# Multiplying P by the inverse sum on GpSimd in the last ten attention units of an encoder layer

**Profiler page.** One profiled execution on the slowest core, in us unless ns is written; L12 is line 12 of the kernel. 1 busy time (PEld: TensorE's weight loads), 2 busy tenths in 40 slices (PEclk: granted clock), 3 DMA queues, 4 the chain that ended last, 5 costly groups with the idle time before them and its releaser, 6 DMA issues.

```text
span 2010.8 us, 31760 instructions; the slowest of 8 cores (2004.8 to 2010.8 us)
## 1 busy us (share of the span) xinstructions
PE 1936.3 (96%) x10020; PEld 933.3 (46%) x10020; DVE 1297.8 (65%) x1871; ACT 924.8 (46%) x1745; POOL 252.2 (13%) x313
## 2 busy tenths in 40 slices
PE   4999999999999999999998999998999999999998
PEld 3554555455444555544443444444444444444443
DVE  3446656655644564659997888887575575566563
ACT  3341443243101111138887888788654254345231
POOL 1100000000041131100000000000012321330300
PEclk9999999999999999999999999999999999999999
DMA  8976664564296876583448454556654434543333
GB/s 211 199 215 203 202 208 143 193 215 163 91 187 184 239 217 170 177 234 87 100 118 181 85 137 107 130 116 144 179 190 168 179 132 150 189 158 150 146 126 134
DMA packets 165457, 329.63 MB, mean 164 GB/s; under 512 B 92976, under 2 KB 126640, under 8 KB 141488
## 3 DMA queue, kind: packets, MB, share of 16 engines
q1 hardware_dynamic: 159536, 289.86, 45.5%
q0 software_dynamic: 5760, 37.75, 11.4%
HBM read 241.46 MB, written 102.50 MB: 171 GB/s over the span
## 4 chain that ended last, share of the span: by engine, by line
PE 73%; DVE 8%; ACT 7%; issue 6%; DMA 4%; DVEq 0%; POOL 0%; ACTq 0%; SPq 0%; POOLq 0%
PE bank L973 49%; PE bank L1086 11%; PE bank L1073 5%; PE bank L982 3%; DMA ws<-wsl 2%; PE bank L1032 1%; PE bank L1010 1%; DVE sc L1500 1%; ACT sqs L1249 1%; DVE mx L1506 1%; ACT P L1216 1%; ACT th L1267 1%; DMA PT<-P 1%; DVE tt L1572 1%; ACT P L1210 1%
## 5 line engine op out<-in xcount | busy, mean ns | idle before, releaser
L973 PE MATMUL bank<-hT,ws 128*128 128x512 bf16 x5376 | 1199.2, 380 | 15.5 <-DMA ws<-wsl 8.7
L973 PEld LDWEIGHTS bank<-hT,ws 128*128 128x128 bf16 x5376 | 523.7, 98 | 632.6 <-issue 28.2
L1195 ACT ACTIVATE th<-bank 128x512 f32<-128x512 f32 x200 | 115.0, 575 | 560.9 <-PE bank L973 546.8
L1086 PE MATMUL bank<-ws,mixC 128*128 128x512 bf16 x1024 | 241.9, 379 | 0.4 <-DVE mixC L1588 0.4
L1086 PE MATMUL bank<-ws,mixM 128*128 128x512 bf16 x1024 | 241.9, 379 | 0.0
L1279 ACT ACTIVATE junk<-r 128x512 bf16<-128x512 f32 x128 | 80.0, 625 | 292.8 <-DVE r L1599 264.2
L1210 ACT ACTIVATE P<-sc,nm 128x385 bf16<-128x385 f32 x256 | 159.1, 621 | 27.6 <-DMA PT<-P 7.4
L1599 DVE TENSOR_TENSOR r<-r,bank 128x512 f32<-128x512 f32 x128 | 86.9, 683 | 113.0 <-PE bank L1086 112.8
L1216 ACT ACTIVATE P<-P,rden 128x384 bf16<-128x384 bf16 x256 | 136.5, 605 | 47.2 <-DVE rden L1514 47.0
L1086 PEld LDWEIGHTS bank<-ws,mixC 128*128 128x128 bf16 x1024 | 100.1, 98 | 121.5 <-issue 0.9
L1086 PEld LDWEIGHTS bank<-ws,mixM 128*128 128x128 bf16 x1024 | 100.2, 98 | 120.8
(11 more groups left out here) (122 smaller groups left out, 1801.6 us busy)
## 6 DMA issues: line engine op xcount, KB each, us to landing
ws<-wsl POOLq DMA_DIRECT2D x32, 1024.0 KB, 15.6
hT<-ht_d SPq DMA_DIRECT2D x16, 2048.0 KB, 13.3
r<-xs SPq DMA_DIRECT2D x32, 1024.0 KB, 4.9
xin<-xs SPq DMA_DIRECT2D x31, 1024.0 KB, 9.2
y<-r SPq DMA_DIRECT2D x31, 1024.0 KB, 3.8
ht_d<-hT SPq DMA_DIRECT2D x8, 2048.0 KB, 6.3
xn_d<-xn SPq DMA_DIRECT2D x24, 512.0 KB, 4.9
xt<-xn_d SPq DMA_DIRECT2D x96, 128.0 KB, 4.4
```

The lines of the kernel that those rows point to most:

```text
L973: ins = e.matmul(pb[:, 0:n], lhsT=w3[:, k, col:col + 128], rhs=src[:, k, t0:t0 + n], start=(k == 0), stop=(k == 15))
L1086: ins = e.matmul(pb[:, :], lhsT=(mixC, mixM)[kh][j % 2][:, k, blk * 128:blk * 128 + 128], rhs=w8[:, k, :], start=(kh == 0 and k == 0), sto ...
L1195: e.activation(out=t[:, 0:n], in_=banks[bank_of[key]][:, c0:c0 + n], func=AF.Tanh, scale=0.5).then_inc(done, 1)
```

**Old kernel.**

| what | value |
|---|---|
| time, median of 3 runs | 2331.68 us (2331.68, 2376.66, 2045.9) |
| the profiled execution | 2012.37 us, span 2010.8 us |
| busy in it: TensorE, VectorE, ScalarE, GpSimd | 1936.3, 1297.8, 924.8, 252.2 us |
| first and last normalisation in it start (L1216) | 911.6 and 1436.5 us from the start of the span |

**Task.**

```python
def mixer_layer(x, norm_g, w_in, w_dw, b_dw, ln_g, ln_b, w_pw, sink, w_out):
    h = rms_norm(x, norm_g)
    z = h @ w_in                       # 2048 -> 5632
    c_val, c_glu, c_gate, q, k, v, a_gate = jnp.split(z, split_points, axis=-1)
    q, k = apply_rope(q, pos), apply_rope(k, pos)      # 8 heads of 128, 2 KV heads
    conv_out = conformer_conv(c_val, c_glu, ...) * jax.nn.silu(c_gate)
    attn_out = banded_sink_attention(q, k, v, sink) * jax.nn.silu(a_gate)
    return x + jnp.concatenate([conv_out, attn_out], axis=-1) @ w_out

def banded_sink_attention(q, k, v, sink):
    ...
    m = jnp.maximum(jnp.max(s, axis=-1, keepdims=True), sink_f)
    p = jnp.exp(s - m)
    denom = jnp.sum(p, axis=-1, keepdims=True) + jnp.exp(sink_f - m)
    probs = (p / denom).astype(v.dtype)
    o = jnp.einsum("bnkgqj,bnjkd->bnqkgd", probs, vb)
```

**Patch.** In units 54 to 63 GpSimd multiplies the four heads of P by their inverse sums, with a semaphore of its own, and ScalarE no longer does. GpSimd's program has a loop over steps 57 to 70 for it, in which the issues of weight slots 24 to 31 are given steps; in a step the issues, with their waits, come ahead of the normalisation. What waited for ScalarE's normalisation of these units waits for GpSimd's.

```diff
@@ -449,6 +449,7 @@
         hc_sq_done, lnv_ln, lnr_done, ln_tanh, fin_sq = sem("hc_sq_done"), sem("lnv_ln"), sem("lnr_done"), sem("ln_tanh"), sem("fin_sq")
 
         pms_done = sem("pms_done")
+        qnorm_done = sem("qnorm_done")
         sumh_done, sumq_done = sem("sumh_done"), sem("sumq_done")
         mhalf_set, pow_done, fin_pow, tail_done = sem("mhalf_set"), sem("pow_done"), sem("fin_pow"), sem("tail_done")
         tb_zero, tb_done = sem("tb_zero"), sem("tb_done")
@@ -484,6 +485,10 @@
                 return pw_done, 8 * a[0] + a[1] + 1
             return res_done, 16 * a[0] + a[1] + 1
 
+        def normed(n, hh):
+
+            return (pnorm_done, 4 * n + hh + 1) if n < BY_DMA else (qnorm_done, 4 * (n - BY_DMA) + hh + 1)
+
         def stats_before(j):
 
             return 8 * min(j, SUMMED) + max(j - SUMMED, 0)
@@ -662,7 +667,7 @@
                 elif b == 1:
                     e.wait_ge(ogate_done, 56)
                 else:
-                    e.wait_ge(pnorm_done, 256)
+                    e.wait_ge(*normed(63, 3))
                     e.wait_ge(pe_unit, unit_value[("pt", 63, 1)])
                 e.dma_start(out=r[b][:, :], in_=xs[128 + 128 * n:256 + 128 * n, :]).then_inc(r_in[b], 16)
 
@@ -915,8 +920,21 @@
                 spread(j + 2)
                 load_tc(j + 4)
             e.wait_ge(hcp_out, 16)
-            for L in range(22, NSLOT):
-                load_w(L)
+            load_w(22)
+            load_w(23)
+
+            def normalise(n):
+                e.wait_ge(rden_done, n + 1)
+                for hh in range(4):
+                    e.tensor_scalar(out=P[n % 2][:, 384 * hh:384 * hh + 384], in0=P[n % 2][:, 384 * hh:384 * hh + 384],
+                                    scalar1=rden[n % 2][:, hh:hh + 1], scalar2=None, op0=ALU.mult).then_inc(qnorm_done, 1)
+
+            late = {57: (24,), 61: (25, 26), 63: (27, 28), 65: (29, 30), 67: (31,)}
+            for t in range(57, 64 + LAG + 2):
+                for L in late.get(t, ()):
+                    load_w(L)
+                if t - LAG - 2 >= BY_DMA:
+                    normalise(t - LAG - 2)
             e.wait_ge(tb_done, 32)
             def chunk_sums(j, cs):
 
@@ -1015,7 +1033,7 @@
                     pb = claim(("pt", n, g))[:, :].bitcast(BF16)
                     for i in range(2):
                         hh = 2 * g + i
-                        e.wait_ge(pnorm_done, 4 * n + hh + 1)
+                        e.wait_ge(*normed(n, hh))
                         for b in range(3):
                             ins = e.transpose(out=pb[:, 384 * i + 128 * b:384 * i + 128 * b + 128], in_=P[n % 2][:, 384 * hh + 128 * b:384 * hh + 128 * b + 128], identity=identb[:, :])
                     ins.then_inc(pe_unit, 1)
@@ -1283,7 +1301,7 @@
                 n = t - LAG
                 if BY_DMA + 3 <= n < 67:
                     pt_copy(n - 3)
-                if 2 <= n < 66:
+                if 2 <= n < BY_DMA + 2:
                     normalise(n - 2)
                 if t < 64:
                     swap_halves(("q", t), 512)
@@ -1510,7 +1528,7 @@
             def inverse_sum(n):
                 e.wait_ge(exp_done, 4 * n + 4)
                 if n >= 2:
-                    e.wait_ge(pnorm_done, 4 * (n - 2) + 4)
+                    e.wait_ge(*normed(n - 2, 3))
                 e.reciprocal(out=rden[n % 2][:, :], in_=den[n % 2][:, :]).then_inc(rden_done, 1)
 
             def gate_o(n):
```

**Forecast.** TensorE was taken to bound the attention through step 63, ScalarE from step 64. Relief of -7 us plus stalls of +14 us gave +7 us, 0.3%: likeliest 2338 us, range 2010 to 2385 us.

**Outcome.** The kernel now needs 1.4% more time.

Twenty timed executions of each kernel ran side by side. The changed kernel took 2048.53 us in the median (lowest 2032.4), the kernel before 2023.76 us (lowest 2008.97). The ratio is 1.0138, 95% interval 1.0103 to 1.0173: slower, by less than 2%. Lowest against lowest the loss is 23.4 us. The medians are over all twenty executions, while the ratio leaves out those in which the cores of one die or of both ran longer at a lower clock (two of the changed kernel's), so it isn't the quotient of the medians.

A forecast was written before the change was run, and what follows sets the result against it.

The forecast's parts named there:

- within 2%: Whole kernel: changed time within 2% of before, chance 0.91; faster by over 2% 0.04, slower by over 2% 0.05.
- the sum: Attention's last steps: -7 us from ScalarE's relief and +14 us from TensorE's stalls give +7 us, 0.3%.
- An operation costs 0.35 to 0.86 us, so each stall is 3 to 5 us: Steps 61, 63, 65, 67: TensorE stands 0.5 + 1.1 + 1.4 to 3.5 us in each, about +14 us.
- ScalarE paces the steps from 64 on; its relief is worth about 7 us: From step 64: ScalarE's chain closes about 1.5 us sooner per step; TensorE's 8.07 us idle caps it, about -7 us.
- the term of -7 us: Six or seven steps from 64 on: time won by taking 2.4 us per step off ScalarE.
- In steps with a weight load the whole unit lies open, in the others it is hidden: Steps 61, 63, 65, 67: GpSimd's 1.4 to 3.5 us unit delays TensorE; without a load it starts a step ahead.

**Why the prediction was wrong.**

The change moved the normalisation of ten attention units from ScalarE to GpSimd. I forecast slower by 7 us, 0.3%, with the likeliest verdict "within 2%". The direction and the verdict hold; the size doesn't. The kernel lost 1.38%, and 23.4 us from lowest to lowest. Only the difference can be compared: the likeliest time, 2338 us, was built on a median of three executions, 2331.68 us, where twenty gave 2023.76; and the range of 2010 to 2385 us was so wide that the measured time lies in it by no merit of the sum.

**The main cause.** In four steps (61, 63, 65 and 67) GpSimd waits for a gate projection before it issues weight loads, and only then begins to normalise, while TensorE needs P right after that same projection. TensorE's idle time ahead of the transposes was 5.31, 5.30, 5.81 and 4.78 us in these steps, 21.2 us. With the normalisation put ahead of the loads, and nothing else changed, the stage from gate projection 57 to the first output product fell from 102.33 to 75.47 us (medians over eight cores; 77.66 before the change) and the kernel took 2012.24 us, 0.9958 of the kernel before. The operation on GpSimd took 1.24 us there too. So the loss came from the order, and the slow operation set how long each stall was.

**"An operation costs 0.35 to 0.86 us, so each stall is 3 to 5 us": this step failed.** It is the term that was mis-sized. The operation took 1.239 us and a unit 4.9 us. In step 61 the way from the end of the projection to the product with V was 0.7 us to the issue, 1.15 us for the loads, 4.9 us for the unit and about 0.4 us for the last transposes: 7.2 us, where it had been 0.67, so 6.5 us more. With that price my own sum gives 4 x (0.5 + 1.1 + 4.9) - 7 = +19 us instead of +7. The sum also took 14 us for four stalls of 3 to 5 us, which are 12 to 20 us, near the low end and without a reason. I had scaled from GpSimd's copy and add by elements, as if another kind of operation had to lie between them; it lay above both. The same trace had a warning: GpSimd's sum of two bf16 tensors of 128x512 took 3202 ns, where the f32 add of that shape took 1153.

With GpSimd multiplying only half the columns the operation took 0.757 us, inside my range, and the stage still grew by 12.7 us, against 4 x (0.5 + 1.1 + 3.0) - 7 = 11.4 us by my own sum. The stalls stand as I described them; that the total comes so near is in part luck, since two other terms were off, as the next parts show. The remaining 12 us of the loss, from 90.38 to 102.33 us, came with the dearer operation.

**"ScalarE paces the steps from 64 on; its relief is worth about 7 us": in the main not borne out.** With no engine normalising these units the stage shortened by 4.5 us, and TensorE's idle time in it by only 2.1 us, from 9.61 to 7.48 (medians over eight cores). TensorE still waited 2.50 us for VectorE's gating in step 64, as before (2.51). I had taken nearly all of TensorE's 8.07 us of idle time for ScalarE's, from the busy times alone, though the wait that I showed ended with VectorE's gating. About 7 us of idle time did go in the changed kernel, but not by the relief: on core 2 the waits for VectorE fell from 8.44 to 1.61 us while TensorE stood at the stalls, and were 7.61 us again once the stalls were gone. That the term of -7 us fits the loss is luck.

**"In steps with a weight load the whole unit lies open, in the others it is hidden": right for the eight units of steps 61 to 68.** The trace shows the four stalls at exactly the steps with a load, two in the part where TensorE is full and two in the part where it isn't. The last two units, which have no load, lay open too, for 2.3 us together instead of 0.5.

**What the sum left out: the clock.** After each of the four stalls TensorE ran at 1.2 GHz for a while; a projection behind the first took 5.22 instead of 3.62 us. On core 2 the same work of the stage took 75.30 instead of 67.56 us, at a mean granted clock of 0.85 instead of 0.98: 7.7 us. Without the stalls, with the same work on GpSimd, the clock of the stage was 1.00. The Trainium skill, "TensorE: Matmul & The Clock Gate", Part 1, says that the array's clock depends on how busy TensorE was lately. By that rule the trace agrees. On this core the 23.9 us of the stage are then 21.2 us of stalls, 7.7 us of slower work and about 2 us more in the last two units, less 7 us of other waits that ran out during the stalls.

The Trainium skill, "GPSIMD Engine Reference", section 3.1, gives a best case of about 1.8 cycles per element at 1.2 GHz; for 384 columns that would be about 0.58 us, an estimate. The trace doesn't reach it, with 1.239 us. By the 1.2 GHz of the Trainium skill, "GPSIMD Engine Reference", section 1, the measured 2.51 ns per column would be 3.0 cycles, an estimate too. The Trainium skill, "GPSIMD Engine Reference", section 4.1, calls operations with one tensor input roughly line-rate. This case measured otherwise for a multiplication by a per-partition scalar, 3.2 ns per column against 2.3 for the f32 add, so the measured price decides.

**What stays open.** Between 23.4 us from lowest to lowest and the 28 us that the ratio gives (0.0138 x 2010) lie executions in which a few cores ended some 7 to 30 us late. In the profiled one of the changed kernel a DMA transpose that landed late cost TensorE 30.0 us on one core, in units before the changed steps. Traces of the other changed kernels show such transposes too: a wait of 24.4 us with the normalisation ahead of the loads, 24.9 us with none. The one trace of the kernel before has none that took over 17.3 us to land, and no wait for one over 6.1 us, on any core. Executions of before in which one core or a few end 15 to 25 us late exist as well, without a trace. Whether the change makes the late transposes more frequent wasn't tried. Nor is it known why the clock had returned by the next projection after the second stall and not after the first.

**What to carry to other kernels.**

When work moves to an idle engine, look first at what that engine's program already waits for: an in-order wait ahead of the new work exposes its whole length (here 6.5 us per stall), while the same work ahead of the wait can be free. Price an operation on the new engine from a row of the same kind and form, and where there is none, look at every row of that engine, the dear ones too, and widen the range beyond the neighbours instead of interpolating between them. Before calling an engine the pace-maker, read what ends TensorE's waits, and not the busy times. An idle gap on TensorE can cost more than its length, as the matmuls behind it may run at the lower clock.

**What the runs showed of the hardware.**

- GpSimd's multiplication of bf16 by a per-partition scalar took 1239 ns for 128x384 and 757 ns for 128x192: 2.51 ns per column and about 0.28 us fixed. Its add of f32 took 1153 ns for 128x512, so here one bf16 tensor input was dearer per column than two of f32; its sum of two bf16 tensors of that shape, kept as f32, took 3202 ns in one group.
- Stalls of 2.6 to 3.3 us at the first transpose, followed by three of 0.7 to 0.9 us, were followed by the lower clock each time: 1.48 or 1.49 us for the product with V instead of 0.81. The next projection took 5.22 us after the first of them, and 3.40 us (15 matmuls) after the second. With half the columns a stall of 2.08 us, followed by three of 0.4 us, left the product with V at 0.81 us. Before the change a gap of 2.51 us in step 64 left the next projection at 3.61 us, while another of 2.51 us in step 66 was followed by one of 5.20 us.
- A DMA transpose of P took 3.7 us to land in the median and 41.2 us once on one core, and TensorE waited 30.0 us for it. In the kept traces of the other changed kernels the longest took 35.6 to 44.0 us.
